# Down projection by seven block products for eight, one pair of row tiles at a time

**Profiler page.** How to read it: one execution, slowest core, us unless ns; L and a number is a source line. 1 busy time by engine, 2 the same in 40 slices (tenths; PEclk the granted TensorE clock), 3 DMA queues, 4 the chain that set the end, 5 groups by cost and what they waited for, 6 DMA issues and landing times.

```text
span 2414.3 us, 43007 instructions; the slowest of 8 cores (2397.7 to 2414.3 us)
## 1 busy us (share of the span) xinstructions
PE 2325.7 (96%) x15027; PEld 1396.0 (58%) x15116; DVE 1263.4 (52%) x2423; ACT 812.9 (34%) x1651; POOL 159.4 (7%) x301
## 2 busy tenths in 40 slices
PE   5999999999999999999999999999999999999987
PEld 3454454444555577766754577777777776444433
DVE  5425344446444554456742577777777774233323
ACT  4435444434121344411112644444444442011003
POOL 1000000000000000000000000000000000000001
PEclk9999999999999999999999999999999999999999
DMA  8423444534777788878553745444445436955354
GB/s 234 93 52 71 119 118 112 141 91 91 204 202 192 172 205 209 201 163 191 108 158 64 224 92 109 91 77 73 76 77 103 96 75 149 270 104 122 61 111 167
DMA packets 117826, 318.00 MB, mean 132 GB/s; under 512 B 11972, under 2 KB 15668, under 8 KB 113942
## 3 DMA queue, kind: packets, MB, share of 16 engines
q0 software_dynamic: 41424, 149.77, 35.5%
q1 hardware_dynamic: 76184, 165.39, 21.4%
HBM read 379.36 MB, written 80.16 MB: 190 GB/s over the span
## 4 chain that ended last, share of the span: by engine, by line
PE 91%; DMA 2%; DVE 2%; ACT 2%; issue 2%; SPq 0%; POOL 0%; another core or an unknown queue 0%; DVEq 0%; ACTq 0%; POOLq 0%
PE ps L1014 47%; PE ps L1025 39%; PE ps L1209 1%; DMA ring<-wflat 1%; DMA a_xb<-xo 1%; PE ps L1202 1%; ACT L1361 1%; PE ps L1178 1%; PE ps L1035 1%; PE ps L1189 1%; DMA a_S<-sgla 1%; ACT a_Ao L1361 0%; PE ps L1048 0%; PE ps L1186 0%; DMA o_convs<-a_uo 0%
## 5 line engine op out<-in xcount | busy, mean ns | idle before, releaser
L1014 PE MATMUL ps<-a_nT,ring 128*128 128x406 bf16 (+3 forms) x2784 | 508.5, 340 | 2.1 <-ACT a_ogT L1361 1.5
L1014 PEld LDWEIGHTS ps<-a_nT,ring 128*128 128x128 bf16 x2784 | 268.8, 98 | 225.4 <-issue 25.6
L1014 PE MATMUL ps<-ring,a_act 128*128 128x512 bf16 (+1 forms) x1725 | 363.9, 381 | 9.8 <-DMA ring<-wflat 7.3
L2602 POOL DMA_DIRECT2D ring<-wflat x276 | 147.8, 545 | 2173.3 <-PE ps L1014 1221.8
L1014 PEld LDWEIGHTS ps<-ring,a_act 128*128 128x128 bf16 (+1 forms) x1760 | 163.4, 99 | 210.2 <-issue 21.4
L1704 DVE TENSOR_TENSOR a_zs<-a_zs,ps 128x512 f32<-128x512 f32 (+1 forms) x132 | 90.7, 687 | 251.2 <-PE ps L1014 239.1
L1025 PE MATMUL ps<-a_n2T,ring 128*128 128x305 bf16 x1344 | 189.0, 293 | 0.0
L1025 PE MATMUL ps<-a_S,a_T 128*128 128x305 bf16 x1344 | 189.0, 293 | 0.0
L1025 PE MATMUL ps<-a_S,ring 128*128 128x305 bf16 x1344 | 188.9, 293 | 0.0
L1025 PEld LDWEIGHTS ps<-a_S,ring 128*128 128x128 bf16 x1344 | 131.0, 97 | 44.3
L1025 PEld LDWEIGHTS ps<-a_S,a_T 128*128 128x128 bf16 x1344 | 130.8, 97 | 44.5
(11 more groups left out here) (181 smaller groups left out, 2796.8 us busy)
## 6 DMA issues: line engine op xcount, KB each, us to landing
ring<-wflat POOLq DMA_DIRECT2D x276, 512.0 KB, 8.3
a_S<-sgla SPq DMA_DIRECT2D x64, 512.0 KB, 5.9
o_glas<-a_S SPq DMA_DIRECT2D x64, 512.0 KB, 4.6
gate_d<-a_gst SPq DMA_DIRECT2D x32, 304.5 KB, 11.1
a_gbuf<-gate_d SPq DMA_DIRECT2D x32, 304.5 KB, 7.4
a_xb<-xo SPq DMA_DIRECT2D x9, 1024.0 KB, 12.0
a_z<-xo SPq DMA_DIRECT2D x9, 1024.0 KB, 15.4
h_d<-a_z SPq DMA_DIRECT2D x9, 1024.0 KB, 5.0
```

The costliest lines, as they stand in the source:

```text
L1014: ins = pe.matmul(ps[p0:p0 + M, b, 0:N], lhsT=lhs(kc), rhs=rhs(kc), start=kc < split, stop=kc >= kcn - split)
L2602: pool.dma_start(out=C.ring[:, s * SLOT + c0:s * SLOT + c1], in_=src[:, c0:c1]).then_inc(S.w[s], 16)
```

**Starting point.**

- median of 3 runs: 2410.51 us (2410.08 to 2413.79)
- profiled execution, its own time: 2415.87 us
- span of the profile, slowest core (2): 2414.3 us
- spans of the eight cores: 2397.7 to 2414.3 us
- granted clock of TensorE, by core: 0.987 to 0.995
- TensorE (PE) busy: 2325.7 us, 96%
- VectorE (DVE) busy: 1263.4 us, 52%
- ScalarE (ACT) busy: 812.9 us, 34%

**Reference program.**

```python
def layer(x, ...):                     # D_MODEL 2048, D_FF 5632
    n = rmsnorm(x, norm_mix_g)
    proj = n @ w_in
    ...                                # short convolution and gated linear attention
    h = x + merged @ w_o
    n2 = rmsnorm(h, norm_ffn_g)
    a, gt = split(n2 @ w_ffn_up, 2)
    gc, ffn_new = causal_dwconv(gt, ffn_prev, ffn_conv_w)
    ff = (silu(gc + ffn_conv_b) * a) @ w_ffn_down      # the change is in this product
    return h + ff, ...
y = rmsnorm(h + ff, final_norm_g)
```

**Change tried.** Eleven of the twelve blocks (all but (0, 1)) are split in halves of K and of columns, and rows 0 to 511 stand against rows 512 to 1023: a block of activations, two by two, times a block of weights, two by two, done in seven products. A pair is row tile x with row tile x + 4. Each product is `h` matmuls (6 or 8) of 256 columns, and each is followed by an add of its PSUM bank into the residual, so that P1, P6, P5 and P3 accumulate in one bank and P7 and P4 in another while VectorE reads the sums in between. VectorE makes three mixes of a part's activations, a fourth in place (`SD`, in two halves each), and four mixes of each weight block (`TD`). Row tiles from 8 on are multiplied whole. Two parts are on chip at a time: the order is part 1, 0, 2, 0, 1, part 1 is stored too, and four visits load their part from memory (`part_in`). The residuals of groups 0 and 1 are both stored and read back for the end. The last two blocks are no longer interleaved.

```diff
+MT, MR = 4, 512
+DPRODS = ["P1", "P2", "P6", "P7", "P5", "P4", "P3"]
 PRODS = ["P1", "P7", "P6", "P4", "P5", "P2", "P3"]
...
-    return [(0, 1), (1, 1), (0, 0), (1, 0), (0, 2), (1, 2), (2, 1), (2, 0), (2, 2), (3, 0), (3, 1), (3, 2)]
+    return [(0, 1), (1, 1), (0, 0), (1, 0), (0, 2), (1, 2), (2, 2), (3, 2), (2, 0), (3, 0), (2, 1), (3, 1)]
+
+
+def visit(g, p):
+
+    return 2 if p == 2 else {1: 0, 0: 1}[p] if g < 2 else {0: 3, 1: 4}[p]
...
-        self.last = list(range(R.NO - 2)) + [R.NO - 1, R.NO - 2]
-        for g, p in down_order()[:-2]:
+        self.down()
+
+    def touched(self, key, g, ti, halves):
+
+        self.prev[key] = [self.touch.get((g, ti, j)) for j in halves]
+        for j in halves:
+            self.touch[g, ti, j] = key
+
+    def whole_tiles(self, g, p, tiles, blk, under):
+        for i, ti in enumerate(tiles):
+            self.add("D", g, p, ti, banks=(self.nbank(8) if p == KEPT and g == 0 else self.bank(6 + i % 2),), blk=blk)
+            self.touched(("D", g, p, ti), g, ti, (0, 1))
+            self.complete(g, p, ti)
+            for it in under.get(i, ()):
+                self.add(*it)
+
+    def pairs(self, g, p, pairs, blk, under, often):
+
+        k = 0
+        for pr in DPRODS:
+            for x in pairs:
+                bank = {"P2": 2, "P7": 4, "P4": 4}.get(pr, 0) + x % 2
+                key = ("DM", g, p, x, pr)
+                self.add(*key, banks=(self.bank(bank),), blk=blk)
+                top = pr in ("P1", "P2", "P3")
+                self.touched(key, g, x if top else x + MT, (int(pr in ("P3", "P7", "P5")),))
+                if pr == "P4":
+                    self.complete(g, p, x + MT)
+                elif pr == "P3":
+                    self.complete(g, p, x)
+                for it in under.get(k, ()):
+                    self.add(*it)
+                if k % 2 or often:
+                    self.close()
+                k += 1
+
+    def complete(self, g, p, ti):
+        if p != (2 if g < 2 else 1):
+            return
+        self.prev["sq", g, ti] = [self.touch[g, ti, j] for j in range(2)]
+        self.add("sq", g, ti)
+        if g < 3:
+            self.queue.append(("zg", g, ti))
+        else:
+            self.queue.append(("fin_a", ti))
+            if self.fin is not None:
+                self.queue.append(("fin_b", self.fin))
+            self.fin = ti
+
+    def close(self):
+        if self.queue:
+            it = self.queue.pop(0)
+            self.add(*it)
+            if it == ("zg", 1, self.done[1][-1]):
+                self.add("part_in", 3)
+
+    def down(self):
+        R = self.R
+        rest = list(range(2 * MT, R.NO))
+        self.first = [4, 5, 6, 7, 0, 1, 2, 3] + rest
+        self.done = [rest + [4, 0, 5, 1, 6, 2, 7, 3]] * 3 + [[4, 0, 5, 1, 6, 2, 7, 3] + rest]
+        self.prev, self.touch, self.queue, self.fin = {}, {}, [], None
+        order = self.order = down_order()
+        self.whole_tiles(0, 1, self.first, self.next_blk(), {
+            2: [("SD", 0, 0, 1)], 3: [("SD", 0, 0, 3), ("SD", 0, 0, 2)], 4: [("SD", 0, 0, 4), ("SD", 0, 1, 1)],
+            5: [("SD", 0, 1, 2), ("SD", 0, 1, 3)], 6: [("SD", 0, 1, 4)], 7: [("TD", 1, 1, 1), ("TD", 1, 1, 2)]})
+        for x in range(1, len(order)):
+            g, p = order[x]
             b = self.next_blk()
-            before = None
-            for ti in self.last:
-                self.add("D", g, p, ti, banks=(self.nbank(8),), blk=b)
-                if p == 2 and before is not None:
-                    self.add("zg", g, before)
-                before = ti
-            if p == 2:
-                self.add("zg", g, before)
-            if (g, p) in ((1, 1), (1, 2)):
-                self.add("z_in", 2 if p == 1 else 3)
-        self.add("z_back")
-        b1, b2 = self.next_blk(), self.next_blk()
-        before = None
-        for i in range(R.NO + TAIL):
-            if i < R.NO:
-                self.add("D", 3, 1, self.last[i], banks=(self.nbank(8),), blk=b1)
-            if i >= TAIL:
-                ti = self.last[i - TAIL]
-                self.add("D", 3, 2, ti, banks=(self.nbank(8),), blk=b2)
-                if before is not None:
-                    self.add("fin_b", before)
-                self.add("fin_a", ti)
-                before = ti
-        self.add("fin_b", before)
+            v = visit(g, p)
+            last = x + 1 == len(order)
+            new = not last and visit(*order[x + 1]) != v
+            if not last:
+                self.whole_tiles(g, p, rest, b, {})
+            under = {0: [("TD", g, p, 3)], 1: [("TD", g, p, 4)]}
+            if v and visit(*order[x - 1]) != v:
+                under[0] = [("SD", v, 1, 3), ("TD", g, p, 3)]
+                under[3] = [("SD", v, 1, 4)]
+            self.pairs(g, p, (0,), b, under, last)
+            self.pairs(g, p, (1,), b, {}, last)
+            if last:
+                self.pairs(g, p, (2,), b, {}, True)
+                self.pairs(g, p, (3,), b, {}, True)
+                self.whole_tiles(g, p, rest, b, {})
+                break
+            n = order[x + 1]
+            u2, u3 = {}, {4: [("TD",) + n + (1,)], 5: [("TD",) + n + (2,)]}
+            if new:
+                u2 = {1: [("SD", v + 1, 0, 1)], 3: [("SD", v + 1, 0, 3)], 5: [("SD", v + 1, 0, 2)]}
+                u3[1] = [("SD", v + 1, 0, 4)]
+                u3[6] = [("SD", v + 1, 1, 1), ("SD", v + 1, 1, 2)]
+            self.pairs(g, p, (2,), b, u2, False)
+            self.pairs(g, p, (3,), b, u3, False)
+            if (g, p) in ((1, 1), (3, 2)):
+                self.add("part_in", v + 2)
+            elif (g, p) == (1, 0):
+                self.add("z_in")
+            elif (g, p) == (3, 0):
+                self.add("z_back")
+        while self.queue:
+            self.close()
+        self.add("fin_b", self.fin)
...
+        self.td = [(tx if i == 3 else t)("td%d" % (i + 1), [128, 8, MR // 2], BF16) for i in range(4)]
...
+        z23 = [t("zs%d" % i, [128, 512]) for i in range(2 * no)]
+        z01 = [ar.at("zs%d" % i, [128, 512], F32, o5 - 2048 * (i + 1)) for i in range(2 * no + 2)]
+        self.zg = [z01[0:no], z01[no:2 * no], z23[0:no], z23[no:2 * no]]
+        self.zback = [z01[0:no], z01[no:2 * no]]
+        self.gfin = z01[2 * no:]
+        self.dact = [pact, act1, pact, act2, pact]
+        self.ds = [sp, sa1, sp, sa2, sp]
...
+    def act_ready(v):
+
+        if v == 0:
+            q.wait_ge(S.actb, 3 * sum(DPARTS[KEPT]))
+        else:
+            for sem in S.act_in[v % 2]:
+                q.wait_ge(sem, K.act_at(v))
+
+    def product(bk, h, lhs, rhs, opens):
+
+        b = bk[0]
+        for k in range(h):
+            ins = pe.matmul(ps[:, b, 0:MR // 2], lhsT=lhs(k), rhs=rhs(k), start=opens and k == 0, stop=k == h - 1,
                             skip_group_check=True)
         ins.then_inc(S.full[b], 1)
 
@@ -1323,14 +1435,39 @@
                 mixed(bk[0], lambda k: blk[:, 8 + k, 128:256], lambda k: L.S[3][:, k, i0:i0 + R.SUB], False)
         elif kind == "D":
             g, p, ti = a
-            c0, n = DPARTS[p]
+            n, v = DPARTS[p][1], visit(g, p)
             blk = block(st.blk)
             m = R.OUT[ti][1]
-            if p == KEPT:
-                q.wait_ge(S.actb, 3 * (c0 + n))
-            else:
-                q.wait_ge(S.act_in[p], 16 * n)
-            group(bk[0], m, 512, lambda kc: L.act[c0 + kc][:, ti * 128:ti * 128 + m], lambda kc: blk[:, kc, :], n, col_split(m))
+            act_ready(v)
+            group(bk[0], m, 512, lambda kc: L.dact[v][:, kc, ti * 128:ti * 128 + m], lambda kc: blk[:, kc, :], n, col_split(m))
+        elif kind == "DM":
+            g, p, x, pr = a
+            v, h = visit(g, p), DPARTS[p][1] // 2
+            blk = block(st.blk)
+            act_ready(v)
+            clear(bk[0])
+            act, (s1, s2, s3), t, made = L.dact[v], L.ds[v], L.td, 4 * (P.order.index((g, p)) - 1)
+            r0, r1 = slice(x * 128, x * 128 + 128), slice(MR + x * 128, MR + x * 128 + 128)
+            if pr == "P1":
+                product(bk[0], h, lambda k: act[:, k, r0], lambda k: blk[:, k, 0:256], True)
+            elif pr == "P2":
+                product(bk[0], h, lambda k: act[:, h + k, r0], lambda k: blk[:, h + k, 0:256], True)
+            elif pr == "P6":
+                q.wait_ge(S.td, made + 2)
+                q.wait_ge(S.sd, 8 * v + 6)
+                product(bk[0], h, lambda k: s2[:, k, r0], lambda k: t[1][:, k, :], False)
+            elif pr == "P7":
+                q.wait_ge(S.td, made + 3)
+                q.wait_ge(S.sd, 8 * v + 7)
+                product(bk[0], h, lambda k: s3[:, k, r0], lambda k: t[2][:, k, :], True)
+            elif pr == "P5":
+                product(bk[0], h, lambda k: s1[:, k, r0], lambda k: t[0][:, k, :], False)
+            elif pr == "P4":
+                q.wait_ge(S.td, made + 4)
+                product(bk[0], h, lambda k: act[:, h + k, r1], lambda k: t[3][:, k, :], False)
+            elif pr == "P3":
```

(201 more changed lines are left out.)

38 lines of the change are left out of this document (12 added, 26 removed).

**After the run.** Change in run time: +0.98%.

The changed kernel takes 2436.83 us (median of 5 runs), the kernel before, on the same chip, 2413.27 us. The ratio is 1.0098, with a 95% interval of 1.0086 to 1.0111. In some executions the cores of one die, or of both, run at a lower granted clock and take longer (one run of the changed kernel, 2664 us; two of ten with short mixes, 2732 and 2824 us; eight of fourteen of the kernel before that ran beside the experiments), and these are left out of every ratio.

A forecast was written before the change was run, and what follows sets the result against it. TensorE was taken to set the time where the change acts. From 2410.5 us: less 34 (matmuls) and 7 (ring wait), plus 15 (weight mixes), 14 (activation mixes) and 4 (reloads), giving 2402 us, range 2385 to 2421.

The forecast's parts named there:

- The adds alone fit: Down projection, one pair at a time: a 0.42 us add fits beside the one product between, 0.66 or 0.88 us; no stops counted.
- The matmuls saved, 34 us: In 11 blocks, 1280 matmuls of 219 ns (280 us) become 2240 of an estimated 110 ns (246 us).
- The wait of 7 us for the weight ring: Down projection: the 7.3 us wait for a weight block should mostly go, as the last two blocks no longer run interleaved.
- Weight mixes, 15 us: Two mixes behind P1 and P2 of each block delay P6's add some 2.6 us; P5 stalls about 1.4 us, 11 blocks.
- activation mixes, 14 us: At the four changes of part, the activation mixes add some 3.5 us each, all on the path.
- Reloads, 4 us: Waits allowed for reloading 4.9 MB of activations beside 3.7 MB of weights in two blocks of about 23 us, twice.
- the strong rival of 10 us more at each change of part: Late reloads at both changes of part make VectorE hold the adds: 10 us more each, 2422 us; slower overall had 0.25.
- The forecast's other side: Whole kernel: slower than before instead of faster, chance 0.25; strongest way there was late reloads, 2422 us.

**Why the prediction was wrong.**

The main cause of the loss is that with a single pair of row tiles TensorE waits again and again for VectorE's add: between a product and the next on the same PSUM bank lies only one other product. The down projection of core 1, one of the odd cores (role b, 1088 rows) that set the end, has 98 such stops for 60 us, against one wait of 7.5 us for weights before. With two pairs taking turns, and the same matmuls, adds, mixes and loads, the stops fall to 33 us and the kernel from 2436.8 to 2400.7 us, faster than before by 0.55%.

The forecast, 2402 us, had the mechanism by half: it expected stops, but 33 us of them (with its waits for loads) where there are 60. The step that failed is "The adds alone fit", which put every stop by adds without a mix at nothing, where they cost 14 us on core 1; together with the finish of tiles, 7 us, which was not in the sum, that is most of the missing 27 us.

- **The matmuls saved, 34 us.** Right as a mechanism. One of 256 columns comes every 0.109 us, as estimated (0.110). On core 1 TensorE's time outside stops fell from about 324 to 298 us, 25 us. Most of the missing 9 us is the clock, which the prediction had left out: 17 us at 1.2 GHz in the down projection, some 8 us lost.
- **The wait of 7 us for the weight ring goes.** Right; no core's waits name the ring any more.
- **"The adds alone fit."** This step failed. It set an add of 0.42 us against a product of 0.66 us (6 matmuls) or 0.88 us (8), and left out what lies around the add: 0.38 us from the start of the last matmul to the start of the add, and 0.15 us from the add's end to the next matmul. The round trip is 0.95 us, against 0.76 us with 6 matmuls a product and 0.98 us with 8. On core 1, 31 stops are this bare round trip, 6 us, and another 18, 8 us, are adds queued behind other adds or one that comes late. With most of the mixes cut to 16 elements, a block with 6 matmuls a product still had 10 bare round trips among its 12 stops; with the add then cut from 0.42 to 0.29 us none of the 10 was left, and the kernel took 17 us less.
- **Weight mixes, 15 us, and activation mixes, 14 us.** Nearly right. The durations were right (1.22 and 0.95 us) and so was the place: 28 stops of core 1 have a mix before the add, 37 us, of which 4 us is the one behind a store told below, so 33 us for the 29 forecast. A plain block with 8 matmuls a product stops for 2.5 to 2.8 us where 1.4 was forecast, and for 4.9 us where tiles are finished in it, because P6 also waits, behind the adds of the whole tile, and the scaling of a finished tile stands before the add that P5 needs. The first block of a new part stops for 6 to 7 us. Cutting most of the mixes to 16 elements brought 27 us (2409.6 us): 20 us of stops, the rest mostly clock.
- **The four blocks with 6 matmuls a product** (K chunks 0 to 11) show all of this at once. Each stops 13 times, 5.5 to 6.2 us, of which the bare round trips are 1.1 to 1.7 us and the stops with a mix about 4 us. They take 25 to 27 us for 22.2 us before: worse than not changed.
- **The last block.** Not in the sum. It stops for 8.5 us on core 1, 8.9 us on core 0, as the products there have an instruction of the finish behind them. Some 5 us of it has no mix; VectorE, which takes its instructions in order, stands there for up to 2.3 us on ScalarE's squares while the add that TensorE needs is behind it. In role a the tail behind the last matmul also grew, from 16.5 to 22.8 us on core 0. No run isolated either.
- **Reloads, 4 us, and the strong rival of 10 us more at each change of part.** TensorE and VectorE never wait for the reloaded activations. The one stop related to a transfer is in the first block of products of role b, 3.9 us on core 1 and 6.0 us on core 5: the first weight mix waits 2.3 and 2.0 us for a store of the output `o_ffn`, and two mixes and the adds follow. The forecast's other side came true in sign, by another road.
- **Which core is the slowest.** The forecast read role a. Role b has one row tile of 64 between the mixes and the next products, 1.9 us of matmuls, where role a has two, 5.3 us. The mixes at a change of part stop role b for up to 3.1 us at a time and role a for 1.4 us; that the whole tiles are the reason is read from the traces, no run isolated it. Only role b then spends 17 to 31 us at the lower clock, which costs it some 8 to 15 us, and it sets the end.

Open: in the profiled executions the down projection of role a begins at 2013 to 2021 us, before the change at 2015 to 2025 us. No run isolated that; it doesn't move the end, which role b sets.

**What to carry to other kernels.**

When a product accumulates in a bank that another engine must read first, count the round trip from the start of the last matmul to the start of the next one on that bank: the matmul's own latency, the signal, the read and the signal back, here 0.95 us for a read of 0.42 us. Put at least that much other work of TensorE between the two, plus the longest run of instructions that may stand before the read in its queue, here 1.2 us for a mix and 1.9 us for a mix and a scaling. Seven products for eight saves an eighth of the matmuls and no more, so by an estimate a loss of 0.1 us for each product of 0.66 us already uses it up, and of 0.13 us for one of 0.88 us: here two independent pairs in turn brought 36 us.

**What the runs showed of the hardware.**

- Matmuls of 128 by 128 with 256 columns follow each other every 0.109 us at the full clock. The add of a product's result on VectorE starts 0.38 us after the start of the product's last matmul, and a matmul waiting for the add starts 0.15 us after the add's end.
- The granted clock of core 1 fell to 0.5 right behind stretches in which TensorE was busy for 28 to 49% of 4 to 8 us, the longest stop in them being 3.9 us in one and 3.1 and 2.9 us in the others. So stops gathered at one place cost a second time.
- The profile's waits understate many short stops: 42 us in 44 waits on core 1, where the starts of the matmuls show 60 us in 98 gaps.
